# A gated decoder layer on eight cores: second halves of F1's accumulators copied by ScalarE, and one more split unit

## The chip, the cores and the metric

The kernel runs on all eight cores of one Trainium2 chip. Each core does its own share of the tokens and reads the whole set of weights. The metric is the device time of the slowest core, in microseconds (us).

## The reference

One layer of a decoder, on 1,024 prompt tokens and 8 × 4 sampled ones. What matters here is the channel mixer near its end, and what stands around it:

```python
x = x + m @ w_o
hf = _rmsnorm(x, g_ffn)
x = x + jnp.square(jax.nn.relu(hf @ w_ff1)) @ w_ff2
gate = jax.nn.sigmoid(_rmsnorm(x, g_ple) @ w_ple_gate + b_ple_gate)
x = x + gate * (p_l @ w_ple)
```

`w_ff1` is 1024 x 4096 and `w_ff2` 4096 x 1024, in float32. Ahead of it lie the input projection, a 31-tap depthwise convolution, a gated spatial mixing and their projections.

## The kernel before, in words

A core has 132 token columns (128 of the prompt, 4 sampled); features lie on the partitions. The weights come in the order of use as chunks of 16 blocks of 128 x 128 (1 MB each) into a ring of eight slots, by transfers that SyncE issues as slots come free. The stages follow each other: A, V, U, GATES, B, AO, PE, O, F1 (`w_ff1`), F2 (`w_ff2`), G. An output tile is 128 features; its product is accumulated in a PSUM bank of `acc`.

**Two kinds of product.** A native one multiplies float32 weights straight from the ring (`product`, L431). A split one (`split_product`, L456 and L464) uses weights that were taken apart: ScalarE makes the high part (`w_hi`, L624, two instructions of 128 x 1024 for a chunk), VectorE the low part (`w_lo`, L944, two instructions, float16). A split tile's bank then holds two halves of 132 columns: in the first the high weights times the high rows, to which the low weights' products are added, in the second the high weights times the low rows. Both halves have to be added.

**F1** has 16 units, one for each chunk; a unit p is two output tiles in two neighbouring banks. Six banks are used in turn, so unit p + 3 can be written when unit p has been read. `F1_NATIVE` lists the native units; the others are `SPLIT_PAIRS`. For each unit, in this order:

- VectorE waits for both tiles, adds the two halves of a split unit out of PSUM into `halves` (L1051, one reduce over 528 elements), turns the squares of unit p - 1 into float16 (`square_16`, L937), makes `relu` (L1056), and then makes the low parts that `LOW_AT` lists for the unit's two tiles (L944);
- ScalarE waits for `relu` of the unit, squares it twice (L731 into `f_hl`, L732 into `f`), and then makes the high parts that `HIGH_AFTER` lists for the two tiles (L624);
- GpSimd (POOL) subtracts the high part of the squares, `f_hl` (L799).

The engines run these in program order, so a waiting instruction holds everything behind it on its engine. There are four pairs of buffers for high and low parts, and `HIGH_AFTER`, `LOW_AT` are worked out from the list of split chunks: the high part of a chunk is made when the buffer that it takes has been used by TensorE, its low parts one or two units later. F2's first tile needs the float16 squares and the low rows of all 16 units at its end.

Of the kernel before, what the change touches and what calls it, by code (L numbers as in the profile page):

```python
# [25 lines left out]
ALU = mybir.AluOpType  # L26
# [50 lines left out]
G_SPLIT = (1, 2)  # L77
F1_NATIVE = (0, 5, 10, 15)
SPLIT_SLOTS = 4
# [121 lines left out]
def build(nc, io):  # L201
    ctx = ExitStack()
    with ctx:
# [86 lines left out]
        w_hi_done, w_lo_done, mid_tile_done = sem("w_hi_done"), sem("w_lo_done"), sem("mid_tile_done")  # L290
        summed, g_summed = sem("summed"), sem("g_summed")
        gb_hi_done, gb_lo_done, gb_16_done = sem("gb_hi_done"), sem("gb_lo_done"), sem("gb_16_done")
# [28 lines left out]
        def two_rows(ring, p):  # L321

            return ring[:, p % 2 * 2:p % 2 * 2 + 2, :]

        def aux_bank(name):
# [274 lines left out]
        def _(act):  # L600
# [11 lines left out]
            def high_parts(chunks):  # L612

                for q in chunks:
                    if q < early_slots:
# [6 lines left out]
                    for part in range(2):  # L622
                        high, _, raw = split_part(q, part)
                        act.activation(high, raw, ACT.Copy, scale=UP).then_inc(w_hi_done, 1)  # L624


# [98 lines left out]
            act.wait_ge(v_stored, 16)  # L725
            for p in range(KF // 2):
                act.wait_ge(relu_done, p + 1)
                if p >= 2:
                    act.wait_ge(f_lo_done, p - 1)
                    act.wait_ge(f_16_done, p - 1)  # L730
                act.activation(f_hl[:, 2 * p:2 * p + 2, 0, :], two_rows(relu, p), ACT.Square)  # L731
                act.activation(two_rows(f, p), two_rows(relu, p), ACT.Square).then_inc(f_done, 1)  # L732
                for i in (2 * p, 2 * p + 1):
                    high_parts(HIGH_AFTER.get(FIRST["F1"] + i, []))
            for i in range(KD):
# [88 lines left out]
        def _(dve):  # L824
# [219 lines left out]
            for p in range(KF // 2):  # L1044
                j = FIRST["F1"] + 2 * p
                done(j + 1)
                banks = acc[:, bank_of(use_of(j)):bank_of(use_of(j)) + 2, 0:2 * N]
                source, inverse_rms = banks[:, :, 0:N], rstd[:, 0:N]
                if p in SPLIT_PAIRS:
                    source, inverse_rms = two_rows(halves, p), rstd_down[:, :]  # L1050
                    dve.tensor_reduce(source, banks.rearrange("p b (s t) -> p b t s", s=2), AX_X, ALU.add).then_inc(summed, 1)  # L1051
                if p:
# [155 lines left out]
```

## Time and profile before

| what | us |
|---|---|
| median of 3 runs | 294.94 (294.56 to 295.73) |
| the profiled execution, its own time | 296.42 |
| its span on the slowest core (core 2) | 294.7 |
| spans of the eight cores | 292.7 to 294.7 |
| TensorE busy on core 2 | 284.9 |
| VectorE busy | 249.4 |
| ScalarE busy | 164.9 |
| GpSimd busy | 56.6 |

The profile is of one execution. Its own time is that of the whole program, its span runs from the first to the last instruction of a core. Times inside the trace count from the span's start. Busy time says what an engine did, not that it set the end: the chain and the starts of single instructions say that.

### The profile page before, as it was taken

How to read it: one execution, taken by the hardware profiler on the slowest of the kernel's cores; microseconds unless marked ns; L12 is line 12 of the kernel's file. 1: busy time of each engine (PE TensorE's matmuls, PEld its weight loads, DVE VectorE, ACT ScalarE, POOL GpSimd, SP SyncE). 2: the span in 40 equal slices, each digit the busy share in tenths (PEclk: the TensorE clock that was granted, in tenths of full speed). 3: DMA queues.
4: the chain of work that ended last, by engine and by line, in shares of the span. 5: the costliest groups of instructions: out<-in, count | busy, mean ns of one | idle time of the engine just before them, and what ended most of it. 6: DMA issues, size and time to landing. Idle time of an engine off the chain costs nothing.

```text
span 294.7 us, 6598 instructions; the slowest of 8 cores (292.7 to 294.7 us)
## 1 busy us (share of the span) xinstructions
PE 284.9 (97%) x2634; PEld 279.4 (95%) x2634; DVE 249.4 (85%) x567; ACT 164.9 (56%) x302; POOL 56.6 (19%) x92
## 2 busy tenths in 40 slices
PE   8899999999999999999999999999999999999992
PEld 8799999999999999999999999999999999999991
DVE  1459999999999856959479689999999999994784
ACT  3322113222358535949063796785859688876383
POOL 1021222100000022000027470353325110021000
PEclk9999999999999999999999999999999999999997
DMA  7999999999999999999999999999999999995001
GB/s 165 311 329 331 350 329 343 334 258 323 341 320 338 374 272 295 324 318 319 325 348 323 299 325 323 321 313 315 331 340 329 340 343 325 351 336 194 0 3 73
DMA packets 13711, 87.16 MB, mean 296 GB/s; under 512 B 1648, under 2 KB 2416, under 8 KB 3824
## 3 DMA queue, kind: packets, MB, share of 16 engines
q1 hardware_dynamic: 12240, 83.70, 86.6%
q10 hardware_dynamic: 1440, 3.04, 3.7%
q8 instruction: 21, 0.34, 0.5%
q14 instruction: 10, 0.08, 0.1%
HBM read 85.13 MB, written 1.60 MB: 294 GB/s over the span
## 4 chain that ended last, share of the span: by engine, by line
DVE 51%; PE 23%; DMA 10%; ACT 6%; issue 6%; POOL 1%; SPq 0%; ACTq 0%; DVEq 0%; POOLq 0%
DVE acc L893 18%; DVE w_lo L944 18%; PE acc L456 10%; DMA weights_ring<-weights_in 7%; PE acc L431 7%; PE acc L464 5%; DMA x<-x_in 3%; DVE halves L1051 3%; ACT w_hi L624 2%; DVE relu L1056 2%; ACT vn L672 2%; DVE sq L832 1%; DVE f L937 1%; DVE vsq L832 1%; PE aux L511 1%
## 5 line engine op out<-in xcount | busy, mean ns | idle before, releaser
L944 DVE SCALAR_TENSOR_TENSOR w_lo<-weights_ring,w_hi 128x1024 f16<-128x1024 f32 x80 | 98.4, 1271 | 2.9 <-ACT w_hi L624 2.9
L431 PE MATMUL acc<-h,weights_ring 128*128 128x132 f32 (+1 forms) x832 | 100.3, 280 | 0.0
L431 PEld LDWEIGHTS acc<-h,weights_ring 128*128 128x128 f32 x832 | 99.4, 189 | 0.0
L624 ACT ACTIVATE w_hi<-weights_ring 128x1024 fp32r<-128x1024 f32 x80 | 79.7, 1047 | 12.9 <-PE acc L464 7.5
L893 DVE SCALAR_TENSOR_TENSOR acc<-glu,taps,acc 128x128 f32<-128x128 f32 x232 | 60.6, 348 | 0.0
L456 PE MATMUL acc<-f_hl,w_hi 128*128 128x264 f32 x256 | 35.4, 290 | 0.2 <-DVE f L937 0.2
L456 PE MATMUL acc<-xg_hl,w_hi 128*128 128x264 f32 x224 | 33.9, 293 | 0.4 <-DVE relu L1056 0.4
L456 PEld LDWEIGHTS acc<-f_hl,w_hi 128*128 128x128 f32 x256 | 32.2, 189 | 0.4 <-POOL f_hl L799 0.4
L456 PEld LDWEIGHTS acc<-xg_hl,w_hi 128*128 128x128 f32 x224 | 28.8, 189 | 0.6 <-DVE relu L1056 0.6
L799 POOL TENSOR_TENSOR f_hl<-f,f_hl 128x264 fp32r<-128x264 f32 x16 | 19.1, 1195 | 34.1 <-ACT f L732 34.1
L431 PE MATMUL acc<-gate_b,weights_ring 128*128 128x132 f32 x160 | 19.3, 278 | 0.1
L431 PEld LDWEIGHTS acc<-gate_b,weights_ring 128*128 128x128 f32 x160 | 18.5, 190 | 0.3 <-ACT gate_b L717 0.3
L799 POOL TENSOR_TENSOR xg_hl<-gate_b,xg_hl 128x132 fp32r<-128x132 f32 x16 | 10.0, 623 | 42.3 <-ACT xg_hl L739 39.5
L464 PE MATMUL acc<-xg,w_lo 128*128 128x132 f16 x224 | 18.0, 222 | 0.0
L464 PE MATMUL acc<-f,w_lo 128*128 128x132 f16 x256 | 17.9, 221 | 0.0
L464 PEld LDWEIGHTS acc<-f,w_lo 128*128 128x128 f16 x256 | 15.0, 97 | 0.8
L799 POOL TENSOR_TENSOR m_hl<-m,m_hl 128x132 fp32r<-128x132 f32 x8 | 7.8, 976 | 40.6 <-ACT m_hl L706 40.5
L431 PE MATMUL acc<-conv,weights_ring 128*128 128x132 f32 x128 | 14.6, 276 | 0.0
L431 PEld LDWEIGHTS acc<-conv,weights_ring 128*128 128x128 f32 x128 | 14.5, 190 | 0.0
L731 ACT ACTIVATE f_hl<-relu 128x264 fp32r<-128x264 f32 x16 | 6.7, 418 | 13.6 <-DVE relu L1056 13.6
L464 PEld LDWEIGHTS acc<-xg,w_lo 128*128 128x128 f16 x224 | 13.0, 97 | 1.3
L456 PE MATMUL acc<-gb_hl,w_hi 128*128 128x264 f32 x96 | 13.7, 291 | 0.0
(132 smaller groups left out, 335.1 us busy)
## 6 DMA issues: line engine op xcount, KB each, us to landing
weights_ring<-weights_in SPq DMA_DIRECT2D x77, 1024.0 KB, 16.1
weights_ring<-first_tiles_in SPq DMA_DIRECT2D x4, 512.0 KB, 9.8
v_out<-vn ACTq DMA_DIRECT2D x1, 792.0 KB, 10.3
wm<-ws_t_in ACTq DMA_DIRECT2D x1, 512.0 KB, 9.7
bs_p<-bs_p_in ACTq DMA_DIRECT2D x1, 512.0 KB, 19.1
x<-x_in SPq DMA_DIRECT2D x1, 324.0 KB, 3.8
x<-x_in ACTq DMA_DIRECT2D x1, 324.0 KB, 8.7
y_out<-m SPq DMA_DIRECT2D x1, 264.0 KB, 2.1
```

The costliest lines, as they stand in the source:

```text
L431: last = pe.matmul(bank(j, n), w, operand(k), start=k == 0, stop=k == depth - 1)
L456: pe.matmul(bank(j, 2 * N), w_hi[q % SPLIT_SLOTS][:, n * P:(n + 1) * P], hl(k), start=k == 0, stop=False)
L464: return pe.matmul(bank(j), w_lo[q % SPLIT_SLOTS][:, n * P:(n + 1) * P], low(k), start=False, stop=stop)
L624: act.activation(high, raw, ACT.Copy, scale=UP).then_inc(w_hi_done, 1)
L672: act.activation(vn[:, k, :], vt[:, k, :], ACT.Identity, scale=col(LNV_G, k), bias=col(LNV_B, k)).then_inc(vn_done, 1)
L731: act.activation(f_hl[:, 2 * p:2 * p + 2, 0, :], two_rows(relu, p), ACT.Square)
L799: pool.tensor_tensor(hl[:, :, 1, :], rows, hl[:, :, 0, :].bitcast(F32), ALU.subtract).then_inc(done, 1)
L832: dve.tensor_tensor(out, a, b, ALU.add).then_inc(folded, 1)
L893: dve.scalar_tensor_tensor(out=dst, in0=src, scalar=w, in1=sums[:, i, :], op0=ALU.mult, op1=ALU.add).then_inc(conv_step, 1)
L944: dve.scalar_tensor_tensor(out=lower, in0=raw, scalar=UP, in1=high.bitcast(F32), op0=ALU.mult, op1=ALU.subtract).then_inc(w_lo_done, 1)
L1051: dve.tensor_reduce(source, banks.rearrange("p b (s t) -> p b t s", s=2), AX_X, ALU.add).then_inc(summed, 1)
L1056: dve.scalar_tensor_tensor(out=two_rows(relu, p), in0=source, scalar=0.0, in1=over_tiles(inverse_rms, 2), op0=ALU.max, op1=ALU.mult).then_ ...
```

## The change

Three things change. ScalarE copies the second halves of a split F1 unit's two banks to `halves`, in SBUF. VectorE waits for that copy and adds the first halves from PSUM to it with a two-input add over 264 elements, in place of the reduce. ScalarE's high parts of a unit are no longer both made behind the squares: the first instruction stands between the copy and the wait for `relu`, the second behind the squares. And F1's native units are 0, 7 and 15 in place of 0, 5, 10 and 15, so 13 units are split where 12 were, and the lists of high and low parts are worked out anew.

```diff
-F1_NATIVE = (0, 5, 10, 15)
+F1_NATIVE = (0, 7, 15)
...
+        def pair_of_banks(p, half):
+
+            first = bank_of(use_of(FIRST["F1"] + 2 * p))
+            return acc[:, first:first + 2, half * N:(half + 1) * N]
...
             for p in range(KF // 2):
+                highs = high_halves(HIGH_AFTER.get(FIRST["F1"] + 2 * p, []) + HIGH_AFTER.get(FIRST["F1"] + 2 * p + 1, []))
+                if p in SPLIT_PAIRS:
+                    done(FIRST["F1"] + 2 * p + 1)
+                    act.activation(two_rows(halves, p), pair_of_banks(p, 1), ACT.Copy).then_inc(halves_moved, 1)
+                    next(highs, None)
                 act.wait_ge(relu_done, p + 1)
                 if p >= 2:
                     act.wait_ge(f_lo_done, p - 1)
                     act.wait_ge(f_16_done, p - 1)
                 act.activation(f_hl[:, 2 * p:2 * p + 2, 0, :], two_rows(relu, p), ACT.Square)
                 act.activation(two_rows(f, p), two_rows(relu, p), ACT.Square).then_inc(f_done, 1)
-                for i in (2 * p, 2 * p + 1):
-                    high_parts(HIGH_AFTER.get(FIRST["F1"] + i, []))
+                for _ in highs:
+                    pass
...
-                banks = acc[:, bank_of(use_of(j)):bank_of(use_of(j)) + 2, 0:2 * N]
-                source, inverse_rms = banks[:, :, 0:N], rstd[:, 0:N]
+                source, inverse_rms = pair_of_banks(p, 0), rstd[:, 0:N]
                 if p in SPLIT_PAIRS:
                     source, inverse_rms = two_rows(halves, p), rstd_down[:, :]
-                    dve.tensor_reduce(source, banks.rearrange("p b (s t) -> p b t s", s=2), AX_X, ALU.add).then_inc(summed, 1)
+                    dve.wait_ge(halves_moved, SPLIT_PAIRS.index(p) + 1)
+                    dve.tensor_tensor(source, pair_of_banks(p, 0), source, ALU.add).then_inc(summed, 1)
```

`high_halves` is `high_parts` as a generator that stops behind each of a chunk's two instructions.

On ScalarE, in F1's second and third units of the kernel before, the rows read (the numbers behind w_hi are its four buffers):

```order
L731 ACTIVATE f_hl<-relu 128x2x132
L732 ACTIVATE f<-relu 128x264
L624 ACTIVATE w_hi_94<-weights_ring 128x1024 x2
L731 ACTIVATE f_hl<-relu 128x2x132
L732 ACTIVATE f<-relu 128x264
L624 ACTIVATE w_hi_96<-weights_ring 128x1024 x2
```

and in the same two units of the changed kernel:

```order
L741 ACTIVATE halves<-acc 128x264
L634 ACTIVATE w_hi_94<-weights_ring 128x1024
L747 ACTIVATE f_hl<-relu 128x2x132
L748 ACTIVATE f<-relu 128x264
L634 ACTIVATE w_hi_94<-weights_ring 128x1024
L741 ACTIVATE halves<-acc 128x264
L634 ACTIVATE w_hi_96<-weights_ring 128x1024
L747 ACTIVATE f_hl<-relu 128x2x132
L748 ACTIVATE f<-relu 128x264
L634 ACTIVATE w_hi_96<-weights_ring 128x1024
```

The copy of a unit stands behind the second high part of the unit before it, and a high part stands between the copy and the squares.

On VectorE, from the low parts of unit 8 to unit 10 of the kernel before:

```order
L944 SCALAR_TENSOR_TENSOR w_lo_93<-weights_ring,w_hi_94 128x1024
L944 SCALAR_TENSOR_TENSOR w_lo_95<-weights_ring,w_hi_96 128x1024
L1051 TENSOR_REDUCE halves<-acc 128x264
L937 TENSOR_SCALAR f_106<-f 128x264
L1056 SCALAR_TENSOR_TENSOR relu<-halves,rstd_down 128x264
L944 SCALAR_TENSOR_TENSOR w_lo_95<-weights_ring,w_hi_96 128x1024
L944 SCALAR_TENSOR_TENSOR w_lo_89<-weights_ring,w_hi_90 128x1024
L937 TENSOR_SCALAR f_106<-f 128x264
L1056 SCALAR_TENSOR_TENSOR relu<-acc,rstd 128x264
```

and in the changed kernel:

```order
L960 SCALAR_TENSOR_TENSOR w_lo_95<-weights_ring,w_hi_96 128x1024
L1067 TENSOR_TENSOR halves<-acc,halves 128x264
L953 TENSOR_SCALAR f_106<-f 128x264
L1072 SCALAR_TENSOR_TENSOR relu<-halves,rstd_down 128x264
L960 SCALAR_TENSOR_TENSOR w_lo_89<-weights_ring,w_hi_90 128x1024
L1067 TENSOR_TENSOR halves<-acc,halves 128x264
L953 TENSOR_SCALAR f_106<-f 128x264
L1072 SCALAR_TENSOR_TENSOR relu<-halves,rstd_down 128x264
```

Unit 10 has become a split one with an add of its own, and units 8 and 9 have one low part behind them where they had two. Over the whole stage, from unit 0 to unit 15, there are 25 low parts between the first relu and the last one, where there were 23.

## Rows read from the trace of the kernel before

**Rows 1.** Windows of F1's second half and F2: us, each engine's busy time, PEclk, DMA.

```profile
206.00:230.50 24.50, 24.32 (x245) 23.73 (x242) 24.50 (x36) 19.57 (x32) 10.02 (x8) 1.00 0.99 335
230.50:273.00 42.50, 42.50 (x466) 41.72 (x467) 38.03 (x49) 31.96 (x48) 5.07 (x7) 1.00 0.91 310
```

**Rows 2.** Timeline of TensorE at F1's end: start us, us, what, x instructions.

```profile
220.23 1.21 PE L456 MATMUL acc<-xg_hl,w_hi 128*128 128x264 f32 x8
...
221.76 3.82 PE L431 MATMUL acc<-gate_b,weights_ring 128*128 128x132 f32 x32
225.33 2.20 PE L456 MATMUL acc<-f_hl,w_hi 128*128 128x264 f32 x16
...
230.42 0.36 PE L456 MATMUL acc<-f_hl,w_hi 128*128 128x264 f32 x1 [0.18 <-DVE f L937]
```

**Rows 3.** Chain of work that ended last, at the same place.

```profile
229.49 0.79 DVE f L937
```

**Rows 4.** Timeline of VectorE in F1.

```profile
184.02 0.43 DVE L1056 SCALAR_TENSOR_TENSOR relu<-acc,rstd 128x264 f32<-128x264 f32 x1
...
188.62 0.43 DVE L1056 SCALAR_TENSOR_TENSOR relu<-halves,rstd_down 128x264 f32<-128x264 f32 x1
188.97 1.22 DVE L944 SCALAR_TENSOR_TENSOR w_lo<-weights_ring,w_hi 128x1024 f16<-128x1024 f32 x1
190.10 0.70 DVE L1051 TENSOR_REDUCE halves<-acc 128x264 f32<-128x528 f32 x1
190.72 0.31 DVE L937 TENSOR_SCALAR f<-f 128x264 f16<-128x264 f32 x1
190.95 0.42 DVE L1056 SCALAR_TENSOR_TENSOR relu<-halves,rstd_down 128x264 f32<-128x264 f32 x1
...
194.38 0.42 DVE L1056 SCALAR_TENSOR_TENSOR relu<-halves,rstd_down 128x264 f32<-128x264 f32 x1
194.73 2.35 DVE L944 SCALAR_TENSOR_TENSOR w_lo<-weights_ring,w_hi 128x1024 f16<-128x1024 f32 x2
...
197.21 0.42 DVE L1056 SCALAR_TENSOR_TENSOR relu<-acc,rstd 128x264 f32<-128x264 f32 x1
...
209.47 0.42 DVE L1056 SCALAR_TENSOR_TENSOR relu<-halves,rstd_down 128x264 f32<-128x264 f32 x1
209.82 2.90 DVE L944 SCALAR_TENSOR_TENSOR w_lo<-weights_ring,w_hi 128x1024 f16<-128x1024 f32 x2
...
212.85 0.42 DVE L1056 SCALAR_TENSOR_TENSOR relu<-acc,rstd 128x264 f32<-128x264 f32 x1
...
227.72 0.42 DVE L1056 SCALAR_TENSOR_TENSOR relu<-acc,rstd 128x264 f32<-128x264 f32 x1
```

**Rows 5.** Timeline of ScalarE in F1, with idle time ahead and its releaser.

```profile
205.04 1.99 ACT L624 ACTIVATE w_hi<-weights_ring 128x1024 fp32r<-128x1024 f32 x2
206.94 0.41 ACT L731 ACTIVATE f_hl<-relu 128x264 fp32r<-128x264 f32 x1
...
209.93 0.43 ACT L731 ACTIVATE f_hl<-relu 128x264 fp32r<-128x264 f32 x1 [0.38 <-DVE relu L1056]
210.26 0.41 ACT L732 ACTIVATE f<-relu 128x264 f32<-128x264 f32 x1
210.58 1.99 ACT L624 ACTIVATE w_hi<-weights_ring 128x1024 fp32r<-128x1024 f32 x2
```

**Rows 6.** Line L712: ns min/median/max, first and last start us.

```profile
L712 ACT ACTIVATE pe_out<-acc x4: 373/388/403, 162.2 to 163.0; 128x264 f32<-128x264 f32 x4
```

**Rows 7.** Timeline of GpSimd in F1.

```profile
195.65 2.25 POOL L799 TENSOR_TENSOR f_hl<-f,f_hl 128x264 fp32r<-128x264 f32 x1 [1.40 <-ACT f L732]
...
210.75 0.89 POOL L799 TENSOR_TENSOR f_hl<-f,f_hl 128x264 fp32r<-128x264 f32 x1 [1.42 <-ACT f L732]
```

**Rows 8.** The same low parts on core 0 (unit 4) and core 7 (unit 14).

```profile
192.66 2.91 DVE L944 SCALAR_TENSOR_TENSOR w_lo<-weights_ring,w_hi 128x1024 f16<-128x1024 f32 x2
223.81 2.34 DVE L944 SCALAR_TENSOR_TENSOR w_lo<-weights_ring,w_hi 128x1024 f16<-128x1024 f32 x2
```

More of the change, by code:

```diff
@@ L290, in build @@
         w_hi_done, w_lo_done, mid_tile_done = sem("w_hi_done"), sem("w_lo_done"), sem("mid_tile_done")
-        summed, g_summed = sem("summed"), sem("g_summed")
+        summed, g_summed, halves_moved = sem("summed"), sem("g_summed"), sem("halves_moved")
         gb_hi_done, gb_lo_done, gb_16_done = sem("gb_hi_done"), sem("gb_lo_done"), sem("gb_16_done")
@@ L612, in high_parts, with high_halves @@
             def high_parts(chunks):
+                for _ in high_halves(chunks):
+                    pass
+            def high_halves(chunks):
                 for q in chunks:
@@ L624, in high_parts @@
                         act.activation(high, raw, ACT.Copy, scale=UP).then_inc(w_hi_done, 1)
+                        yield
             act.dma_start(cols[:, :], io["cols"]).then_inc(cols_loaded, 16)
@@ L732, in _ @@
                 act.activation(two_rows(f, p), two_rows(relu, p), ACT.Square).then_inc(f_done, 1)
-                for i in (2 * p, 2 * p + 1):
-                    high_parts(HIGH_AFTER.get(FIRST["F1"] + i, []))
+                for _ in highs:
+                    pass
             for i in range(KD):
```

## The prediction

> **What bounds the kernel now.** Start with the windows: in F1's second half and in F2 TensorE is busy in practically all of the time, and so is VectorE in F1, 24.50 of 24.50 us; ScalarE has 19.57 [rows 1]. Two engines at their limit side by side means that the order decides, so next comes the place where F2 begins. F2's first tile runs 30 of its 32 high products and then needs the squares of unit 15. TensorE arrives at 230.24 and idles 0.18 us until VectorE's float16 squares are there [rows 2]; the chain shows the same step, 229.49 to 230.28 [rows 3]. So F1 ends by VectorE, and TensorE is 0.18 us behind it. From 230.5 to 273 TensorE never stops [rows 1], so F2 and all behind it begin when this point is reached and move with it, us for us. That settles what to count: the length of VectorE's walk from the first relu of F1 at 184.02 to the last at 227.72, 43.70 us in 15 steps [rows 4], then 2.56 to 230.28 (one low part and the conversion, left as they are).
>
> **TensorE's side.** A split tile takes 1.53 (220.23 to 221.76, 1.50 without the change of kind), so a unit 3.0; a native one takes 3.57 (221.76 to 225.33) [rows 2]. One more split unit frees 0.57 us. If VectorE never mattered, the gain would be 0.57 + 0.18 = 0.75 us. That is the most the change can give.
>
> **VectorE's own work.** By starts: a low part 1.13, the reduce 0.62, the float16 squares 0.20 to 0.23, relu 0.35 [rows 4]. The add has no row. Below it cannot be cheaper than relu, which also takes one operand of 264 elements from PSUM or SBUF and another beside it, 0.35; above, the reduce's 0.62. It streams 264 elements like relu and not 528, so I take 0.35; at 0.62 the nine steps that the copy does not pace would each be 0.27 longer, 2.4 more. Reduces 12 × 0.62 = 7.44 go, adds 13 × 0.35 = 4.55 come, and two low parts 2.27: net -0.6 us. By busy time alone VectorE would come out 0.6 us earlier.
>
> **What the copy makes the walk wait for.** This is where the sum turns. ScalarE runs in order, and the copy of unit p + 1 stands behind the squares and the second high part of unit p. Count from the start of relu(p): it ends at 0.42, ScalarE goes on 0.03 later, squares take 0.33 and 0.32 (209.93, 210.26, 210.58), a high part 0.95 (half of 205.04 to 206.94) [rows 5]. The copy starts at 2.05. Its nearest row is 264 elements from PSUM by ScalarE, 0.39 [rows 6]; with a handoff of 0.04 VectorE can add at 2.48. Add 0.35, squares 0.20: the next relu starts at 3.03. The bounds for the copy, 0.37 to 0.43 (rows 5 and 6), move this by 0.04 at most. Against it stands VectorE's own pace:
>
> - One low part in the step: before 2.33 (188.62 to 190.95) [rows 4]; without the wait it would be 2.03, with it 3.03. There are four such steps (after units 1, 2, 8, 9): 12.12.
> - The step after unit 0 has no high part on ScalarE: squares to 1.10, copy to 1.49, add at 1.53, relu at 2.08.
> - Two low parts: 0.35 + 2.27 = 2.62, later than 2.48, so the copy is hidden: + 0.35 + 0.20 = 3.17, against 3.43 before (190.95 to 194.38) [rows 4]. Eight steps: 25.36.
> - Two low parts into a native unit (7 and 15): 2.82 as before (194.38 to 197.21) [rows 4]; two steps, 5.64.
>
> Sum 2.08 + 12.12 + 25.36 + 5.64 = 45.20, which is 1.50 us longer than the 43.70 of before. The step with one low part loses 0.7, the step with two gains only 0.26.
>
> **Low parts and GpSimd.** The 43.70 has something in it that a count of instructions misses. GpSimd's subtraction starts when the squares are made. Where ScalarE was idle at the end of relu, this is 1.28 after relu's start (209.47 to 210.75), just ahead of the second low part at 1.48. Then the two are in each other's way. In one outcome the pair of low parts takes 2.90 and GpSimd 0.89; in the other 2.35 and GpSimd 2.25 (195.65), having waited for both [rows 4, 7]. So the first outcome costs VectorE 0.56. Where ScalarE came late, because both high parts were behind it, GpSimd started later than the second low part and VectorE lost nothing. In the changed kernel ScalarE is done with the first high part at 3.3 and relu ends at 3.6: it idles at every relu, and every step with two low parts is of the colliding kind. Of the 24 such steps before (after the split units 4, 9, 14 on eight cores) 7 were of the dear kind; the first and the last by core stand in [rows 8]. I take 0.29 × 0.56 for these. In the other 17, GpSimd now runs from about 2.6 to 3.3, beside the add, and the float16 conversion wants to start at 2.97. The last conversion of F1 ran beside a subtraction and took 0.79 where it takes 0.23 alone (190.72 to 190.95) [rows 3, 4]; GpSimd's end near 3.2 makes it 0.22 here, an estimate. Mean 0.29 × 0.56 + 0.71 × 0.22 = 0.32, in seven steps 2.2. The step after a native unit (5 and 10 before, 7 now) was always of the dear kind; with a little left of the subtraction before it I take 0.7. Two steps into native units, 0.16 each: 0.3. Together 3.2, so the walk is 48.4 us, 4.7 longer.
>
> The rule in the Trainium skill that bears on this is in SBUF — State Buffer, Who interferes with whom: VectorE and GpSimd share one pair of ports, an instruction of VectorE with two SBUF inputs or in a two-port mode contends, one with a PSUM input does not, and "Issue order, not op shape, decides who blocks". The trace agrees for the low parts in the cases where the pair took 2.90; in the others GpSimd, issued first, waited all the same. By the rule taken strictly, GpSimd would win each time, which is the third rival below.
>
> **What else moves.** TensorE has up to three units' banks in hand and stalls a little inside F1: low parts of units 5, 6, 12, 13 and 14 now come two units ahead of use or less, where native units 5 and 10 had given time. I find some 3 us of waits, all of them ending before VectorE's end, so they are covered by it; without that cover TensorE would end at about 233. Transfers: slot 7's chunk is freed by TensorE rather than by a low part, some units later than before, and the next ones wait behind it on SyncE. The 16 transfer engines are busy for 0.99 of the window [rows 1], so issues stand in a queue and one that comes a little later lands no later; I cost it at nothing. If the queue ran dry, ScalarE's high parts of F2's first chunks would wait for it, and rival 3's time would be the nearer one. The clock granted is 1.00 in both windows [rows 1]; I leave it there.
>
> **Sum.** 184.02 + 48.4 + 2.56 = 235.0 against 230.28: +4.7 us. The profiled execution's 296.42 becomes 301.1; it stands 1.5 above the median of the runs, so the median of 294.94 becomes 299.6, 1.6% slower. 0.5% is 1.5 us, about what can be told from no change.
>
> **The rivals.**
>
> 1. The other side, faster: the copy is never waited for, because it is made ahead while VectorE lags behind TensorE. VectorE does lag, at unit 15 by 2.4 us (225.33 to 227.72) [rows 2, 4]. Then one low part costs 2.03, five such steps 10.15, and with 25.36 and 5.64 the walk is 41.15; TensorE binds instead, gain 0.75, 294.2. The point from which it decides is a walk of 43.1 us. Against it: ScalarE's copy cannot pass the high part behind unit p's relu, however long the tiles have been ready. Chance 0.13.
> 2. The queue costs what I say, the port nothing more: 45.2 us, +1.5, 296.4. For it: the conversion beside GpSimd is known from one place only, and the wins may shift with 20 ns. With all values between this and the forecast, 0.22, a third of it within 0.5%.
> 3. GpSimd wins every time: seven steps at 0.56, one at 0.6, two at 0.56, 5.6 in all, walk 50.8, +7.1, 302.0. Against it, 17 of 24. Chance 0.10.
> 4. Nothing is seen, since the later stages have slack that I don't find: 294.9. Against it, TensorE's unbroken F2. Chance 0.05.
>
> **How the numbers follow.** The forecast, +3 to +6 us, has 0.50. It, rival 2 and rival 3, with part of the add's upper bound, give 295.9 to 302.3 for the range; the forecast's own is 298 to 301. Slower: 0.50 + 0.10 + two thirds of 0.22, less a little for values I can't place, 0.73. Same: 0.05 + 0.07 + 0.01, 0.13. Faster: rival 1, 0.14.
>
> **What the changed profile would show.** ScalarE idle ahead of f_hl at every unit, about 0.2 to 0.5 us. VectorE idle ahead of the add, about 1.0 us in the steps after units 1, 2, 8 and 9, released by ScalarE's copy, and none in the steps with two low parts. Relu to relu 3.0 in the former, 3.2 to 3.7 in the latter. Add 0.42 busy and copy 0.39. The last relu of F1 some 48 us after the first. TensorE waiting about 2 us for VectorE's last float16 squares, and F2 as long as before. The prediction is wrong if the adds do not wait, if the conversion passes GpSimd freely, or if F2 shortens.

## The result, and the profile after

| | before | after |
|---|---|---|
| median of runs, us | 294.96 (294.56 to 295.73, 4 runs) | 304.50 (304.21 to 304.76, 4 runs) |
| profiled execution: own time, slowest span | 296.42, 294.7 | 304.21, 302.5 |
| first to last relu of F1 | 43.70 (core 2; 43.35 to 44.26 on all eight) | 51.05 (core 0; 51.04 to 51.07 on all eight) |

The ratio is 1.032 (95% interval 1.0297 to 1.0343): 9.5 us slower, where 4.7 were forecast with 302.3 as the upper end. The direction was right, the size and the range were wrong. Some of the experiments below met a lower granted clock, on a whole chip (0.82 to 0.86 in e9, e10 and e11) or on one die (e9b to e12), in the kernel before too, and for these the times are not compared, only the walks and the spans of cores at the full clock.

The page of the profile after, core 0. TensorE is busy in 95% of a span that is 8 us longer, so busy shares say little; the clock row has one slice with a 5 in it, and that slice is the start of F2.

```profile
span 302.5 us, 6630 instructions; the slowest of 8 cores (300.3 to 302.5 us)
...
PE 287.9 (95%) x2634; PEld 280.8 (93%) x2634; DVE 252.2 (83%) x570; ACT 170.9 (56%) x317; POOL 54.3 (18%) x92
...
PEclk9999999999999999999999999999999599999998
```

**VectorE in F1**, the timeline (start, busy time, engine, line, operation, names; in brackets the idle time ahead of it and who ended it). It answers to [rows 4]:

```profile
184.15 0.42 DVE L1072 SCALAR_TENSOR_TENSOR relu<-halves,rstd_down 128x264 f32<-128x264 f32 x1
...
186.67 0.43 DVE L1067 TENSOR_TENSOR halves<-acc,halves 128x264 f32<-128x264 f32 x1 [0.96 <-ACT halves L741]
...
187.22 0.43 DVE L1072 SCALAR_TENSOR_TENSOR relu<-halves,rstd_down 128x264 f32<-128x264 f32 x1
...
190.30 0.43 DVE L1072 SCALAR_TENSOR_TENSOR relu<-halves,rstd_down 128x264 f32<-128x264 f32 x1
190.64 2.91 DVE L960 SCALAR_TENSOR_TENSOR w_lo<-weights_ring,w_hi 128x1024 f16<-128x1024 f32 x2
193.47 0.42 DVE L1067 TENSOR_TENSOR halves<-acc,halves 128x264 f32<-128x264 f32 x1
...
194.02 0.42 DVE L1072 SCALAR_TENSOR_TENSOR relu<-halves,rstd_down 128x264 f32<-128x264 f32 x1
```

A step with one low part takes 3.07 (184.15 to 187.22), 0.96 of it idle, waiting for ScalarE's copy. A step with two takes 3.72 (190.30 to 194.02): nothing idles, but the pair of low parts takes 2.91. The 15 steps of core 0 are 2.25, 3.07, 3.08, 3.72, 3.71, 3.72, 3.38, 3.72, 3.07, 3.08, 3.72, 3.71, 3.72, 3.71, 3.39.

**GpSimd**, its timeline, answers to [rows 7]. Its subtraction goes unhindered each time, 0.89, in the middle of the pair of 190.64:

```profile
191.57 0.89 POOL L815 TENSOR_TENSOR f_hl<-f,f_hl 128x264 fp32r<-128x264 f32 x1 [2.17 <-ACT f L748]
```

**ScalarE** (answers to [rows 5]): a high part, the copy, the next high part, and 0.17 us in hand before the next relu is ready.

```profile
188.33 1.04 ACT L634 ACTIVATE w_hi<-weights_ring 128x1024 fp32r<-128x1024 f32 x1
189.28 0.37 ACT L741 ACTIVATE halves<-acc 128x264 f32<-128x264 f32 x1
189.54 1.05 ACT L634 ACTIVATE w_hi<-weights_ring 128x1024 fp32r<-128x1024 f32 x1
190.76 0.42 ACT L747 ACTIVATE f_hl<-relu 128x264 fp32r<-128x264 f32 x1 [0.17 <-DVE relu L1072]
```

The waits of core 0 from 182 to 240 us (us in total, times, longest):

```profile
DVE halves L1067 <- ACT halves L741: 3.8, 4, 1.0
PE acc L469 <- DVE w_lo L960: 3.7, 6, 1.4
PE acc L461 <- DVE f L953: 2.5, 2, 1.7
```

**TensorE at the start of F2** answers to [rows 2]. Before, one wait of 0.18; now two, 0.72 and 1.74, and behind them 16 high products that take 3.87 where the next 16 take 2.20:

```profile
233.17 0.49 PE L461 MATMUL acc<-f_hl,w_hi 128*128 128x264 f32 x2 [0.72 <-DVE f L953]
235.40 0.56 PE L461 MATMUL acc<-f_hl,w_hi 128*128 128x264 f32 x1 [1.74 <-DVE f L953]
...
237.85 3.87 PE L461 MATMUL acc<-f_hl,w_hi 128*128 128x264 f32 x16
...
242.53 2.20 PE L461 MATMUL acc<-f_hl,w_hi 128*128 128x264 f32 x16
```

The windows say why (length, then busy us and instructions of TensorE, its weight loads, VectorE, ScalarE and GpSimd, then the granted clock, the transfer share, GB/s). Core 0 first, then core 4, which waited as well and kept its clock:

```profile
231.00:236.00 5.00, 2.54 (x18) 2.08 (x18) 5.00 (x7) 3.30 (x5) 1.62 (x2) 0.89 1.01 346
236.00:242.00 6.00, 6.00 (x40) 5.79 (x39) 5.97 (x8) 2.94 (x6) 0.64 (x1) 0.52 1.00 314
```

```profile
236.00:242.00 6.00, 5.87 (x63) 5.76 (x64) 5.96 (x7) 3.68 (x7) 0.12 (x1) 1.00 0.99 317
```

In 6 us core 0 gets 40 products done at a clock of 0.52, the lower of the two levels (1.2 GHz) for nearly all of it; core 4 gets 63 done at 1.00. In the profiled execution six cores had 3.41 us at the lower level here, core 0 6.83 us, core 4 none.

**So two things stand behind the 9.5 us**: a walk that is 7.35 longer, less 0.26 at its end (2.30 from the last relu to the float16 squares, where it was 2.56), and a TensorE that comes out of its wait at half its clock. The experiments price both.

### The profile page after: what moved, and what is told of

Read it like the earlier page. It is cut to its first block, busy times and chain, and to the rows that moved or that the text cites. A ratio compares the mean times of both kernels' runs of the same rounds, so it can differ in the third digit from the quotient of the medians.

```text
span 302.5 us, 6630 instructions; the slowest of 8 cores (300.3 to 302.5 us)
## 1 busy us (share of the span) xinstructions
PE 287.9 (95%) x2634; PEld 280.8 (93%) x2634; DVE 252.2 (83%) x570; ACT 170.9 (56%) x317; POOL 54.3 (18%) x92
## 4 chain that ended last, share of the span: by engine, by line
DVE 44%; PE 35%; issue 8%; ACT 8%; DMA 3%; POOL 1%; ACTq 0%; DVEq 0%; POOLq 0%
DVE acc L909 17%; PE acc L461 14%; DVE w_lo L960 12%; PE acc L436 12%; PE acc L469 7%; ACT w_hi L634 3%; DMA x<-x_in 3%; DVE relu L1072 2%; DVE halves L1067 2%; ACT vn L683 2%; DVE f L953 1%; DVE vsq L848 1%; PE aux L516 1%; DVE rstd L866 1%; DVE sq L848 1%
## 5 line engine op out<-in xcount | busy, mean ns | idle before, releaser
L960 DVE SCALAR_TENSOR_TENSOR w_lo<-weights_ring,w_hi 128x1024 f16<-128x1024 f32 x82 | 103.3, 1297 | 4.5 <-ACT w_hi L634 4.4
L634 ACT ACTIVATE w_hi<-weights_ring 128x1024 fp32r<-128x1024 f32 x82 | 83.1, 1048 | 13.1 <-PE acc L469 12.4
L461 PE MATMUL acc<-f_hl,w_hi 128*128 128x264 f32 x256 | 37.7, 301 | 2.5 <-DVE f L953 2.5
L461 PEld LDWEIGHTS acc<-f_hl,w_hi 128*128 128x128 f32 x256 | 34.2, 199 | 2.8 <-POOL f_hl L815 1.9
L461 PE MATMUL acc<-xg_hl,w_hi 128*128 128x264 f32 x240 | 36.3, 293 | 0.1
L461 PEld LDWEIGHTS acc<-xg_hl,w_hi 128*128 128x128 f32 x240 | 30.9, 189 | 0.2 <-DVE relu L1072 0.2
L815 POOL TENSOR_TENSOR f_hl<-f,f_hl 128x264 fp32r<-128x264 f32 x16 | 14.2, 890 | 46.1 <-ACT f L748 46.1
L815 POOL TENSOR_TENSOR xg_hl<-gate_b,xg_hl 128x132 fp32r<-128x132 f32 x16 | 11.6, 725 | 43.5 <-ACT xg_hl L755 40.6
L436 PE MATMUL acc<-gate_b,weights_ring 128*128 128x132 f32 x128 | 15.3, 278 | 0.0
L436 PEld LDWEIGHTS acc<-gate_b,weights_ring 128*128 128x128 f32 x128 | 14.7, 190 | 0.0
```

The source lines that it names most:

```text
L436: last = pe.matmul(bank(j, n), w, operand(k), start=k == 0, stop=k == depth - 1)
L461: pe.matmul(bank(j, 2 * N), w_hi[q % SPLIT_SLOTS][:, n * P:(n + 1) * P], hl(k), start=k == 0, stop=False)
L815: pool.tensor_tensor(hl[:, :, 1, :], rows, hl[:, :, 0, :].bitcast(F32), ALU.subtract).then_inc(done, 1)
L960: dve.scalar_tensor_tensor(out=lower, in0=raw, scalar=UP, in1=high.bitcast(F32), op0=ALU.mult, op1=ALU.subtract).then_inc(w_lo_done, 1)
```

## The experiments

Each run is compared with runs of the kernel before on the same chip. A step runs from one relu to the next, and "walk" is the time from F1's first relu to its last. A "meeting" is a step in which GpSimd's subtraction is issued just ahead of VectorE's second low part (1.27 and 1.48 us after the start of relu). The one that runs first wins it; the other is held, which shows as a longer record. "One-low" and "two-low" are steps with one and two low parts.

| kernel | median, us | before, us | ratio (95%) | walk, us |
|---|---|---|---|---|
| after | 304.50 | 294.96 | 1.032 (1.0297 to 1.0343) | 51.05 |
| e1, units only | 301.15 | 295.24 | 1.0185 (1.0145 to 1.0225) | 45.43 to 47.70 |
| e2, copy only | 303.04 | 295.24 | 1.0261 (1.0236 to 1.0285) | 49.43 |
| e3, GpSimd writes only | 296.14 | 295.24 | 1.0028 (1.0014 to 1.0041) | 45.42 |
| e4, filler on TensorE | 302.40 | 295.24 | 1.0229 (1.0201 to 1.0258) | 51.04 |
| e5, GpSimd kept busy | 307.28 | 295.89 | 1.0398 (1.0381 to 1.0416) | 53.15 to 54.4 |
| e6, GpSimd waits | 303.47 | 295.89 | 1.0268 (1.0230 to 1.0306) | 50.08 |
| e7, both high parts ahead | 301.93 | 295.89 | 1.0219 (1.0190 to 1.0247) | 48.55 |
| e8, GpSimd waits, in before | 296.86 | 295.89 | 1.0045 (1.0028 to 1.0062) | 45.0 |
| e9b, reduce behind the copy | 315.86 | 308.07 | not compared | 54.57 |
| e10b, late subtraction | 310.96 | 308.07 | not compared | 48.73 |
| e11b, late subtraction, in before | 306.67 | 308.07 | not compared | 47.18 to 47.72 |
| e12, both high parts behind | 317.82 | 308.07 | not compared | 56.98 |

**e1: the kernel before with the new units.**

```diff
-F1_NATIVE = (0, 5, 10, 15)
+F1_NATIVE = (0, 7, 15)
```

> The kernel before with the native units 0, 7, 15 alone; the reduce and both high parts behind the squares stay. Theory (GpSimd's subtraction meets the second low part in nearly every step with two low parts and VectorE loses 0.56 us each time; the new lists make such steps stand next to each other): the walk from F1's first relu to its last is about 49 us against 43.7, and the time is 300 to 303. Rival (the copy that VectorE waits for is the whole of the loss, the units are worth their 0.57 us): walk under 45, time 294.5 to 296.

The time, +5.9 us, is in the range that I gave, but not by the way that I gave: the walk is 45.43 on four cores, 46.9 on three and 47.70 on core 7, where I had expected some 49. The reason is who wins the meetings: behind a split unit, VectorE wins 43 of the 47 meetings that follow a held subtraction. Core 0, VectorE and then GpSimd:

```profile
193.33 0.42 DVE L1056 SCALAR_TENSOR_TENSOR relu<-halves,rstd_down 128x264 f32<-128x264 f32 x1
193.68 2.34 DVE L944 SCALAR_TENSOR_TENSOR w_lo<-weights_ring,w_hi 128x1024 f16<-128x1024 f32 x2
195.95 0.69 DVE L1051 TENSOR_REDUCE halves<-acc 128x264 f32<-128x528 f32 x1
```

```profile
194.60 2.03 POOL L799 TENSOR_TENSOR f_hl<-f,f_hl 128x264 fp32r<-128x264 f32 x1 [1.39 <-ACT f L732]
```

The subtraction of 194.60 is issued 1.27 after relu, 0.21 ahead of the second low part, exactly as in the changed kernel. Here it is the one that is held: 2.03, until 196.6, beside the reduce. The step is 3.44. Where GpSimd wins once (4 of the 47), it goes on winning in the steps that follow, 4.0 each. Part of the +5.9 is not in the walk: cores 0 and 7 had 3.41 and 6.83 us of lower clock at the start of F2, and are the slowest (296.9 and 298.9, the others 294.0 to 296.3).

**e2: the changed kernel with the old units**, `F1_NATIVE = (0, 5, 10, 15)`.

> The changed kernel with the native units 0, 5, 10, 15 of before. Theory (the copy paces steps with one low part at 3.08, and ScalarE is idle at every relu, so that each of the steps with two low parts collides): walk about 49.5 us, time 300.5 to 303. Rival (the thirteenth split unit and the lists are the whole of the loss): walk under 45, time 294 to 296. If both parts alone cost 5 us or more, they overlap, since together they cost 7.4 of walk.

As expected, all eight cores walk 49.43 us, with GpSimd the winner of all eight meetings of a core, and all have 3.41 or 6.83 us of lower clock. The copy alone costs 7.8 us. The two halves of the change are not additive (5.9 and 7.8 alone, 9.5 together).

**e3: nothing of GpSimd's reads.** F1's subtraction is replaced by a write of zeros; the low rows of the squares are left out.

```diff
-                low(f_hl[:, 2 * p:2 * p + 2], two_rows(f, p), f_lo_done)
+                pool.memset(f_hl[:, 2 * p:2 * p + 2, 1, :].bitcast(F32), 0.0).then_inc(f_lo_done, 1)
```

> The changed kernel with GpSimd's subtraction in F1 replaced by a memset of the same 264 columns: it leaves the low parts of the squares out and reads nothing. Theory (the shared reads cost VectorE 0.56 us in ten steps): no low part over 1.3 us, walk 2.25 + 4 x 3.08 + 8 x 3.17 + 2 x 2.82 = 45.6, no stretch at the half clock, time 296 to 297.5. Rival (the wait for the copy is what costs, GpSimd only fills a gap): walk stays above 49 and the time above 302. The Trainium skill, SBUF — State Buffer, Who interferes with whom, says that a GpSimd instruction that only writes does not meet VectorE's second input; by that no pair of low parts is longer than alone.

```profile
190.35 0.43 DVE L1072 SCALAR_TENSOR_TENSOR relu<-halves,rstd_down 128x264 f32<-128x264 f32 x1
190.69 2.35 DVE L960 SCALAR_TENSOR_TENSOR w_lo<-weights_ring,w_hi 128x1024 f16<-128x1024 f32 x2
...
193.51 0.42 DVE L1072 SCALAR_TENSOR_TENSOR relu<-halves,rstd_down 128x264 f32<-128x264 f32 x1
```

The pair takes 2.35 again, the two-low step 3.16 (190.35 to 193.51), the walk 45.42. TensorE waits 0.49 before F2 and no core loses clock there; the time is 0.9 us above before. The walk is 1.72 longer than that of before, but its end is 0.80 shorter (1.76 from the last relu to the float16 squares, where it was 2.56), since the last conversion has no subtraction beside it. So without GpSimd's subtraction all but 0.9 of the 9.5 us is gone, the lost clock that follows from the later end included. It is not a share by itself: the kernel before still has its subtraction, and e7 takes off 2.5 us of walk in another way. The measured pair fits the Trainium skill, SBUF — State Buffer, Who interferes with whom: a VectorE instruction with two SBUF inputs contends with a GpSimd instruction that reads SBUF and not with one that only writes it.

**e4: TensorE kept busy in its wait.** Products that nobody reads stand ahead of the two waits in F2's first tile.

```diff
+                    if stage == "F2" and i == 0 and k in (28, 30):
+                        for _ in range(3 if k == 28 else 7):
+                            pe.matmul(aux[:, 1, 0:P], ones_d[:, :], ones_b[:, :], start=True, stop=True)
```

> The changed kernel with ten more matmuls on TensorE, into a bank that nobody reads, in the two waits of F2's first tile (3 and 7). Theory (TensorE's idle time there is followed by a stretch at the half clock, 3.4 us on most cores and 6.8 on the slowest): walk unchanged at 51.05, clock granted 1.00 through F2's start, time 1.7 to 3.4 us less, 301 to 303. Rival (the clock is not what is left over, F2 is longer for another reason): 304.5 as before.

Core 0's windows, to be read against core 0's above, and core 1's TensorE:

```profile
231.00:236.00 5.00, 4.76 (x43) 4.44 (x40) 5.00 (x7) 3.31 (x6) 1.80 (x2) 1.00 1.01 354
236.00:242.00 6.00, 6.00 (x65) 5.86 (x66) 5.97 (x8) 3.67 (x7) 0.38 (x1) 1.00 0.99 309
```

```profile
236.62 0.36 PE L464 MATMUL acc<-f_hl,w_hi 128*128 128x264 f32 x1 [0.19 <-DVE f L956]
...
237.92 2.18 PE L464 MATMUL acc<-f_hl,w_hi 128*128 128x264 f32 x16
```

The walk is the same to 0.03 us, the clock stays at 1.00 on all cores, the 16 products take 2.18 again, and the time falls by 2.1 us (304.50 to 302.40; by the ratios 2.7). That is the price of the clock in the changed kernel. The 302.4 that is left is what a walk of 51 gives by the sum of the prediction (its third rival, 50.8, gave 302.0).

**e5: GpSimd kept busy.** My first theory of the meetings was that a GpSimd that has just been busy loses: behind a held subtraction it idles 1.40, behind an unhindered one 2.2 to 2.8. Two memsets fill that time.

```diff
                 low(f_hl[:, 2 * p:2 * p + 2], two_rows(f, p), f_lo_done)
+                if p < KF // 2 - 1:
+                    pool.memset(gate_a[:, :, :], 0.0).then_inc(kept_busy, 1)
+                    pool.memset(gated[:, 0:3, :], 0.0).then_inc(kept_busy, 1)
+                    pool.wait_ge(kept_busy, 2 * p + 2)
```

> The changed kernel with two memsets on GpSimd (1056 and 396 columns of buffers that nobody reads there) behind each subtraction of F1, about 1.4 us of writes. In all traces so far GpSimd won the port in 237 of 237 meetings when it had been idle for 2.1 us or more, and in 11 of 71 when it had been idle for 1.4. Theory (what GpSimd did before the meeting decides): the idle time falls from 2.8 to about 1.4 us, VectorE wins most meetings, few low parts of 1.77 us, steps with two low parts 3.2 to 3.4, walk 47 to 49, time 299 to 302. Rival (the add in place of the reduce, or the order of VectorE's own instructions, decides): ten long low parts as before, walk 51, time 304 to 305.

```profile
186.91 0.77 DVE L958 TENSOR_SCALAR f<-f 128x264 f16<-128x264 f32 x1
...
191.46 2.90 DVE L965 SCALAR_TENSOR_TENSOR w_lo<-weights_ring,w_hi 128x1024 f16<-128x1024 f32 x2
```

```profile
196.16 0.82 POOL L816 TENSOR_TENSOR f_hl<-f,f_hl 128x264 fp32r<-128x264 f32 x1 [1.60 <-ACT f L749]
196.93 0.98 POOL L834 MEMSET gate_a<- 128x1056 f32 x1
```

The idle time is down to 1.4 to 1.6 and GpSimd still wins 80 of 80: the theory falls. What it showed instead is that the float16 conversion is held by a memset too (0.77 where it takes 0.28), so one-low steps grow to 3.52 and the time comes out above both of my ranges.

**e6: GpSimd waits for the low parts** before each subtraction but the last.

```diff
+                if p < KF // 2 - 1:
+                    pool.wait_ge(w_lo_done, sum(len(parts) for j, parts in LOW_AT.items() if j <= FIRST["F1"] + 2 * p + 1))
```

> The changed kernel, GpSimd's subtraction of unit p waits for the last low part of the step as well. Theory (the meetings with the second low part cost 0.56 us each; beside the add, 0.35 long, the subtraction does not fit and pushes the float16 conversion back by about 0.2): no long low part, steps with two low parts 3.3 to 3.5, walk 47.3 to 48.5, time 299 to 301, some 4 less. Rival (the subtraction costs VectorE the same wherever it stands): walk 50 to 51.

```profile
191.23 2.35 DVE L962 SCALAR_TENSOR_TENSOR w_lo<-weights_ring,w_hi 128x1024 f16<-128x1024 f32 x2
...
193.84 0.79 DVE L955 TENSOR_SCALAR f<-f 128x264 f16<-128x264 f32 x1
194.56 0.42 DVE L1074 SCALAR_TENSOR_TENSOR relu<-halves,rstd_down 128x264 f32<-128x264 f32 x1
```

```profile
193.73 0.76 POOL L815 TENSOR_TENSOR f_hl<-f,f_hl 128x264 fp32r<-128x264 f32 x1 [3.46 <-DVE w_lo L962]
```

The long pair is gone and 0.50 of its 0.56 is back in the conversion: the subtraction, started at 193.73, is still running at 193.84. The step is 3.66 instead of 3.72 and the walk 50.08, where I had expected 47.3 to 48.5: a miss, and the rival's 50 to 51. Moving the subtraction behind the low parts moves the collision; it doesn't remove it.

**e8: the same wait in the kernel before.**

> The kernel before, GpSimd's subtraction waits for the last low part of the step. Theory: VectorE loses nothing to it, since the reduce out of PSUM, 0.62, is long enough to cover it; walk 42 to 43 against 43.4 to 44.3, but TensorE is next, 0.2 us behind; time 0.2 to 0.8 less than before. Rival (the meetings of before were hidden): the same time.

A miss: 1.0 us lost where 0.2 to 0.8 was to be gained, walk 45.0. Two-low steps are 3.66 here too:

```profile
192.50 0.69 DVE L1053 TENSOR_REDUCE halves<-acc 128x264 f32<-128x528 f32 x1
193.12 0.51 DVE L939 TENSOR_SCALAR f<-f 128x264 f16<-128x264 f32 x1
```

```profile
192.72 0.75 POOL L799 TENSOR_TENSOR f_hl<-f,f_hl 128x264 fp32r<-128x264 f32 x1 [2.91 <-DVE w_lo L946]
```

The subtraction starts 0.2 after the reduce and takes 0.75, so it reaches the conversion by 0.2. In e1 it was issued long before and went off as the low parts ended: 3.44. A held subtraction that is ready when the reduce begins fits into it; one that begins a handoff later doesn't.

**e7: both high parts ahead of the squares.** In the diff a second `next(highs, None)` stands behind the first.

> The changed kernel with both high parts of a unit between the copy and the wait for relu, none behind the squares, so that the next copy follows the squares directly. Theory (the copy is late because a high part stands ahead of it): the adds do not wait, steps with one low part fall from 3.08 to what ScalarE's own work takes, 2.8; ScalarE is late at some relus, so some meetings fall away too; walk 48 to 50.5, time 301 to 304. Rival (the order of ScalarE's high parts does not matter): walk 51, time 304.5.

The four one-low steps fall from 3.07 to between 2.25 and 2.80, 1.8 us together, and the walk to 48.55; the adds behind units 1 and 2 still wait 0.64 to 0.68 for the copy. The other 0.7 of the 2.5 us comes from the two-low steps behind units 3 and 10, where ScalarE is late, the subtraction starts inside the second low part and no meeting takes place: 3.39 instead of 3.72. So 2.5 us of the walk hang on the order of ScalarE's work, 1.8 of them on the wait for the copy. In these two steps the subtraction is held and then holds the conversion, 0.51 instead of 0.28 (core 0, VectorE and then GpSimd):

```profile
193.30 0.51 DVE L954 TENSOR_SCALAR f<-f 128x264 f16<-128x264 f32 x1
```

```profile
192.29 1.38 POOL L816 TENSOR_TENSOR f_hl<-f,f_hl 128x264 fp32r<-128x264 f32 x1 [2.04 <-ACT f L749]
```

**e9, e10, e11** are the same three kernels as e9b, e10b and e11b below. They took 339.78, 336.20 and 337.19 us, beside 337.46 for the kernel before. The walks are 54.57, 49.3 and 50.23; e9's is that of e9b; the other two are 0.6 and 3 us longer than those of e10b and e11b, and in them TensorE comes to F2's start without a wait for the squares.

> The changed kernel with the reduce of before in place of the add; VectorE still waits for ScalarE's copy, which goes to a buffer that nobody reads. It tells what decides the meetings of GpSimd with the second low part, since the idle time of GpSimd does not. Theory (history: a subtraction that was not held up in the step before wins the next meeting; every meeting of the changed kernel stands behind such a one, as ScalarE's order leaves none held): GpSimd wins all, steps with two low parts 3.99, with one 3.35, walk 53 to 54, time 306 to 308. Rival (the add's short time out of PSUM loses the meeting, the reduce keeps it): most pairs of low parts take 2.35, steps with two low parts 3.44, walk 48.5 to 50.

> The changed kernel with ScalarE's second square of the split units behind the second high part, so that the subtraction starts about 2.2 us after relu's start, inside the second low part. Theory (started there it is held until the low part ends and costs VectorE only what it takes away from the float16 conversion, 0.2 to 0.5): no long low part but those after native unit 7, steps with two low parts 3.4 to 3.7, walk 48 to 50, time 300 to 303. Rival (it pushes the conversion as when it waited for the low part, 3.66): walk 50, time 303.5.

> The kernel before with the second square between the two high parts. Theory (the subtraction, started inside the second low part, fits under the reduce and costs nothing; the collisions of before vanish): steps with two low parts 3.43 everywhere, walk 41.8 to 42.5, VectorE's end falls 1.5 us ahead of TensorE's, which then sets F2's start; time 0.2 to 0.8 us less than before, hardly to be told from none. Rival (the subtraction's later start pushes the float16 conversion, as in the kernel where it waited for the low part): steps 3.66, walk 45, time 0.5 to 1 us more.

**e9b: is it the add or the copy's place?** The reduce comes back, but still waits for the copy, which goes to another tile.

```diff
-act.activation(two_rows(halves, p), pair_of_banks(p, 1), ACT.Copy)
+act.activation(gate_a[:, p % 2 * 2:p % 2 * 2 + 2, :], pair_of_banks(p, 1), ACT.Copy)
...
-dve.tensor_tensor(source, pair_of_banks(p, 0), source, ALU.add)
+first = bank_of(use_of(j))
+dve.tensor_reduce(source, acc[:, first:first + 2, 0:2 * N].rearrange("p b (s t) -> p b t s", s=2), AX_X, ALU.add)
```

> The changed kernel with the reduce of before in place of the add; VectorE still waits for ScalarE's copy, which goes to a buffer that nobody reads. Theory (ScalarE's order and what stood before decide the meetings, not the add): GpSimd wins all ten, steps with two low parts 3.99, with one 3.35, walk 54 to 55, time 306 to 309. Rival (the add's short time out of PSUM loses the meetings): most pairs of low parts take 2.35, steps 3.44, walk 48.5 to 50, time 301 to 303.

```profile
191.30 0.43 DVE L1073 SCALAR_TENSOR_TENSOR relu<-halves,rstd_down 128x264 f32<-128x264 f32 x1
191.65 2.90 DVE L960 SCALAR_TENSOR_TENSOR w_lo<-weights_ring,w_hi 128x1024 f16<-128x1024 f32 x2
194.48 0.69 DVE L1068 TENSOR_REDUCE halves<-acc 128x264 f32<-128x528 f32 x1
...
195.30 0.42 DVE L1073 SCALAR_TENSOR_TENSOR relu<-halves,rstd_down 128x264 f32<-128x264 f32 x1
```

GpSimd still wins all ten meetings of every core, the walk is 54.6. So putting the reduce back does not bring VectorE's wins back: in this order each meeting stands behind an unhindered subtraction, and there GpSimd wins with the reduce as with the add. The step is 4.00 where the changed kernel has 3.72, so the add itself is 0.28 a step cheaper than the reduce, as the sum had it.

**e10b: the subtraction behind the second low part.** In split units the second high part moves between ScalarE's two squares, so GpSimd starts 0.95 later.

```diff
                 act.activation(f_hl[:, 2 * p:2 * p + 2, 0, :], two_rows(relu, p), ACT.Square)
+                if p in SPLIT_PAIRS:
+                    next(highs, None)
                 act.activation(two_rows(f, p), two_rows(relu, p), ACT.Square).then_inc(f_done, 1)
```

> The changed kernel with ScalarE's second square of the split units behind the second high part, so that the subtraction starts inside the second low part. Theory (it then costs VectorE only what it takes from the float16 conversion, 0.2): no long low part but the one after native unit 7, steps with two low parts 3.4, walk 49 to 49.5, time 301 to 303. Rival (as dear as a meeting): walk 51, time 304.5.

```profile
190.97 2.35 DVE L962 SCALAR_TENSOR_TENSOR w_lo<-weights_ring,w_hi 128x1024 f16<-128x1024 f32 x2
193.25 0.43 DVE L1069 TENSOR_TENSOR halves<-acc,halves 128x264 f32<-128x264 f32 x1
193.59 0.52 DVE L955 TENSOR_SCALAR f<-f 128x264 f16<-128x264 f32 x1
```

```profile
192.85 1.10 POOL L817 TENSOR_TENSOR f_hl<-f,f_hl 128x264 fp32r<-128x264 f32 x1 [2.32 <-ACT f L750]
```

Now the subtraction is held, goes off when the pair ends and outlasts the add by a quarter of a microsecond: the conversion takes 0.52, the step 3.39. This is the 3.17 + 0.22 of the prediction, measured. The walk is 48.73, a little under what I had expected, and the cores at the full clock have spans of 297.5 to 299.2 where the changed kernel has 300.3 to 302.5. It does not reach the kernel before.

**e11b: the same in the kernel before.**

> The kernel before with the second square between the two high parts. Theory (the subtraction, started inside the second low part, fits under the reduce and costs nothing): steps with two low parts 3.43 everywhere, walk 41.8 to 42.5, TensorE then sets F2's start, time 0.2 to 0.8 us less than before, hardly to be told from none. Rival (the later start pushes the conversion): walk 43.5 to 45, time as before or up to 1 us more.

A miss for both theories: 47.18 (47.7 on core 4) instead of 42, or of 43.5 to 45. In one-low steps the subtraction now starts 2.2 after relu and is still running when the next relu comes, which has two SBUF inputs there, and relu takes 0.98 instead of 0.42:

```profile
186.89 0.98 DVE L1065 SCALAR_TENSOR_TENSOR relu<-halves,rstd_down 128x264 f32<-128x264 f32 x1
```

**e12: both high parts behind the squares** (the changed kernel without the `next(highs, None)`), the copy alone moved in.

> The changed kernel with both high parts behind the squares, as before, and the copy ahead of the wait for relu. Theory (the copy waits for all that ScalarE does behind relu): the copy starts 3.0 us after relu's start where two high parts stand ahead of it, steps 4.0 whether one low part or two, walk 56 to 57, time 309 to 312. Rival (the collisions set the steps, ScalarE's order does not): walk 51, time 304.5.

```profile
192.46 0.43 DVE L1066 TENSOR_TENSOR halves<-acc,halves 128x264 f32<-128x264 f32 x1 [1.91 <-ACT halves L741]
```

The copy then stands behind 1.9 us of high parts, VectorE idles 1.91 in one-low steps, each step between split units but the first is 4.02 and the walk 56.98, as expected. A high part more ahead of the copy costs its 0.95 on VectorE (3.07 to 4.02), which is how the prediction priced the queue; one fewer gave back 0.3 to 0.8 in e7, where the same work moved to the front of relu.

## Why the prediction was wrong, step by step

**Right.** *The place that sets the end*: TensorE waits for VectorE's last float16 squares and F2 begins when they are there. *The queue*: one-low steps 3.07 where I said 3.03, 0.96 us idle where I said 1.0, four times; copy 0.37 against 0.39; the add at relu's price, 0.35 by starts; the step after unit 0 a little short, 2.25 against 2.08. *The sum without the port*, 45.20: e3 measures it as 45.42. *The price of a meeting that GpSimd wins*, 0.56 (3.72 against 3.16). The price of one that it loses, 0.22, did not occur in the changed kernel; the nearest case is e10b's late subtraction, which costs 0.23 (3.39 against 3.16). *TensorE's waits inside F1*: 3.7 us against "some 3", and covered, as e4's time fits the walk alone.

**The step that failed: "Of the 24 such steps before ... 7 were of the dear kind ... I take 0.29 × 0.56 for these."** Measured: 10 meetings of 10 on every core, 80 of 80, went to GpSimd. My terms for the port came to 3.2 us; the walk has 51.05 − 45.42 = 5.6. That is 2.4 us of the 4.8 that are missing. The sample was drawn from one situation only. The 24 steps of [rows 8] all stand behind the first two-low step of a group, in which ScalarE was late and the subtraction had itself been held (1.61 on core 7). In the changed kernel every group begins behind a one-low step, whose subtraction runs unhindered, 0.89. Over all runs, in steps behind a split unit: after an unhindered subtraction GpSimd won each time (after, e2, e4, e5, e9b and the steps of e1 behind its four wins); VectorE only ever won after a held one, 17 of 24 in before and 43 of 47 in e1. In steps behind a native unit GpSimd won always, 16 of 16 in before and 8 of 8 in e1, and that should have warned me that the share was not a property of the pair of instructions. My third rival was the mechanism of the walk, with 0.10 where it should have had most. Its walk of 50.8 was within 0.25; its time, 302.0, was still 2.5 short, for the clock below was missing in it too.

What fixes the winner is not shown. Both instructions are issued at the same moments in either case, and GpSimd's shorter idle time alone does not let VectorE win (e5). The reduce alone does not either (e9b); but all of VectorE's wins are from the two kernels that have the reduce, so whether the add matters behind a held subtraction stays open. "Held before" has two exceptions. In e7 GpSimd won 16 of 16 after a subtraction that had taken 1.38, and behind native units it won the 12 meetings of before and the 5 of e1 whose subtraction before had taken 2.2. The traces show what these 33 have in common: the held subtraction had in its turn held an instruction of VectorE (in e7 the conversion, 0.51 instead of 0.28; behind a native unit the first low part, 1.43 instead of 1.21). In all 60 meetings that VectorE won, the subtraction before had been held by 0.85 us or more (0.75 is what it takes alone) and had held nothing of VectorE's; of such meetings GpSimd won 11 of 71. This too is a regularity of these traces. No run changes one of the two conditions alone, and the cause stays open.

**The second step that failed: "The clock granted is 1.00 in both windows; I leave it there."** I had forecast 2 us of waiting for TensorE (2.46 came) and put down nothing for what follows it, and F2 was to be as long as before. e4 prices the lower clock behind the waits at 2.1 us; core 4, which kept its clock, had the shortest span, 300.3 against 302.5.

**The sum again, by what was measured**: walk +7.35, end −0.26, clock +2.1, together 9.2 of 9.5. This takes core 2 of before and core 0 of after. The start of F1 is not the same on all cores, 182.0 to 184.0 in the profile before (core 2 is the latest) and 181.8 to 182.6 in the one after, so the spans of two single cores can be compared to 2 us only.

**A gain that was never there**: TensorE's 0.57 from one more split unit can only show where TensorE sets F2's start. In the kernel before it did so on cores 3 and 4 alone, the two with the shortest walks (43.38 and 43.35), where it does not wait for the squares; in every other kernel at the full clock it waits. e1 makes this plain: the units alone, with no copy, cost 5.9 us. (The walk from which TensorE would decide is 43.70 − 0.75 = 42.95 by the prediction's own terms, where it has 43.1; nothing hangs on it.)

**What the shorter add is worth** depends on who wins. In the changed kernel, where the subtraction is over before the add starts, it saves its full 0.28 (e9b: 4.00 against 3.72). Where the subtraction is held until the low parts end, the reduce out of PSUM, 0.62 long, is time in which it runs beside VectorE for nothing (e1: two-low step 3.44, just what VectorE's instructions add up to). The add, 0.35, is too short for it, and 0.2 to 0.5 of the subtraction then lands on the conversion. The saving is then nearly all paid back: 3.39 with the add (e10b) against 3.44 with the reduce (e1), and 3.66 against 3.66 where GpSimd waits for the low parts (e6, e8). The Trainium skill, SBUF — State Buffer, Who interferes with whom, says that a `tensor_reduce` never contends on this chip; the runs agree, as the reduce takes 0.69 beside the subtraction (e1) and with none beside it (e9b).

## What to carry to other kernels

Before a share from the trace ("7 of 24") is carried over to a changed order, ask what the cases had in common just ahead of them, and whether the change keeps that. An instruction beside which a held one of another engine can run is cover for it: making it shorter can be worth nothing, as with the reduce and the add of e8 and e6. And when the forecast has TensorE waiting for some us at a stage's start, price the products that follow at the lower clock as one of the cases.

## What the runs showed of the hardware that was not expected

- Two instructions issued 0.21 us apart, always in the same order, are served in either order. Behind a GpSimd subtraction that had been held and had held nothing itself, the later one (VectorE) mostly came first, 17 of 24 and 43 of 47; after an unhindered one it never did, in any run. So the rule of the Trainium skill that the prediction quotes, SBUF — State Buffer, Who interferes with whom, that issue order decides, holds in the second situation and mostly not in the first.
- The float32 to float16 conversion of 264 elements is held by a GpSimd memset as much as by a subtraction (0.73 to 0.77 in e5 and 0.77 to 0.80 in e6, instead of 0.28).
- After waits of 0.72 and 1.74 us with 0.5 us of products between them TensorE fell to 1.2 GHz for 3.41 or 6.83 us on seven cores of eight; the eighth kept 2.4 GHz with the same waits. A single wait of 1.42 us was followed by no loss on any core in e8 and by 3.41 us at the lower level on core 0 of e1; one of 1.7 by 3.41 us on four of the six cores of e10b whose clock was full before it.
